# All 128 first products of the product-key stage in rounded parts, with four buffers for the high parts

## The chip, the cores and the metric

One core of a Trainium2 chip runs the whole program. The metric is the device time of one execution in microseconds (us). TensorE (PE) multiplies, VectorE (DVE), ScalarE (ACT) and GpSimd (POOL) do the elementwise work, and SyncE (SP) issues the transfers from memory.

## What is computed

Two blocks follow each other. The first has two layers, each a token mixer and then a product-key layer, and the change is in the product-key layer alone:

```
q = (xf @ wq).reshape(T, 8, 2, 128)             # T = 256 tokens
s = einsum('thcd,ckd->thck', q, subkeys)
sv, si = top_k(s, 16)
cand = sv[:, :, 0, :, None] + sv[:, :, 1, None, :]
cv, ci = top_k(cand, 16)                        # 16 experts a head, out of 16384
gate = softmax(cv)
act = gelu(einsum('cd,ced->ce', xc, u_tab[ec]))
y = einsum('ce,ced->cd', act * gate, v_tab[ec])
```

The kernel does this densely. It forms gelu(x u) for all 16384 experts, multiplies by a gate matrix that is zero where an expert was not chosen, and multiplies by v.

## The kernel before, around the change

The program is one list of instructions for each engine, written out by hand. An engine waits on marks (`at["u split", l, c]` and the like) that another engine has put behind an instruction. The times of the lists come from nothing but these waits.

A layer of the product-key stage runs so:

- **Queries and keys.** `pe_query`, `pe_query_parts` and `pe_keys` form the queries and the scores of the keys in four groups of heads j.
- **The choice.** `dve_choose(l, j)` does the two top-16 searches on VectorE, for two halves of the tokens each, so that there are eight halves a layer. After them come the gates: ScalarE's Exp behind the mark "gate logits", then the mark "chosen".
- **First products.** `pe_stage1(l, c)` multiplies chunk c of u (128 experts by 1024) with x. There are 128 chunks. A chunk is done in one of two ways. In parts (`parted`: the even chunks, and all from `BEFORE` = 62 on), `act_split_u` on ScalarE copies u to a high part in the rounded format fp32r, `split_u` writes the low part u minus high over u, on GpSimd for the chunks below 64 and on VectorE for those from 64 on, and TensorE does 24 products (high with x high, high with x low, low with x high, for 8 slices). Otherwise (31 odd chunks) TensorE does 8 products in plain f32, which the trace records as 16. `act_stage1` then applies gelu and puts the result into one of 64 held places.
- **Gates.** `pe_build(l, n)` forms the gate matrix of 16 tokens by 32 groups from one-hot operands, which VectorE makes in `dve_keys_hot` and `dve_gates_hot` (four f16 operations); `dve_gate` multiplies the gates into the held chunks.
- **Second products.** `pe_stage2(l, c)` multiplies with v, also in parts.

TensorE's order in a layer is: queries and keys, chunk 0 ahead of the last keys, chunks up to `TURNED` - 1, then a wait for "chosen" and six transposes of the chosen experts, then the rest of the first 62 chunks with 16 builds between them, and then 128 rounds of second products, in which the remaining first products are spread. ScalarE's order follows it: gelu of chunk c, then the high part of chunk c + 4. It does the Exp of the gates after the gelu of chunk `TURNED` - 3. GpSimd does the low parts in order of chunks and nothing else at that time.

In the trace, a first product in parts shows as `bank<-xhi,uhi`, `bank<-xlo,uhi` and `bank<-xhi,ring_rounded`, a plain one as `bank<-xT,ring`. The high part is `uhi<-ring` on ACT L114, and the low part `ring_rounded<-ring,uhi` on L124. The f32 places and the rounded places of the ring have the same room.

Of the kernel before, what the change touches and what calls it, by code (L numbers as in the profile page):

```python
# [6 lines left out]
F32 = mybir.dt.float32  # L7
F16 = mybir.dt.float16
F32R = mybir.dt.float32r
# [3 lines left out]
ACT = mybir.ActivationFunctionType  # L13
# [5 lines left out]
PIECE = 4096  # L19
HALF = PIECE // 2  # L20
HELD = 64
TURNED = 32
BEFORE = 62
ROUTED = 48
AHEAD = 110
# [262 lines left out]
def build(nc, d, out):  # L288
    with ExitStack() as ctx:
        def sb(name, cols, dt=F32):  # L290
            return ctx.enter_context(nc.sbuf_tensor(name, [128, cols], dt))
# [4 lines left out]
        at = Marks()  # L296
        P = Tensor(sem("pe_steps"), at)
        V = Vector(sem("dve_steps"), at)
        A = Scalar(sem("act_steps"), at)
        G = Vector(sem("pool_steps"), at)  # L300
# [4 lines left out]
            pass  # L305
        ringr_t = sb("ring_rounded", NSLOT * PIECE, F32R)
        xtok = sb("xtok", 2048)
        xT_t = sb("xT", 2048)
        cst = sb("cst", NC_COLS)
        pp = sb("pp", NP_COLS)  # L310
# [796 lines left out]
        H = ar3(HELD, 256)  # L1107
        pt = [(phi_t[:, i * 256:i * 256 + 256], plo_t[:, i * 256:i * 256 + 256]) for i in range(3)]
        v_hi = [vhi_t[:, i * 1024:i * 1024 + 1024] for i in range(3)]
        u_hi = [uhi_t[:, i * 1024:i * 1024 + 1024].rearrange("p (c a) -> p c a", c=8) for i in range(2)]  # L1110
        xhi, xlo = [t[:, :].rearrange("p (c t) -> p c t", c=8) for t in (xhi_t, xlo_t)]
        Aoh = [ar(1024).bitcast(F16).rearrange("p (t a) -> p t a", t=16) for _ in range(2)]
        Boh = [ar(512).bitcast(F16).rearrange("p (k t b) -> p k t b", k=2, t=16) for _ in range(2)]
# [26 lines left out]
        bU = bank[6:8]  # L1140
# [3 lines left out]

        parted = [c for c in range(128) if c % 2 == 0 or c >= BEFORE]
        turn = {c: i for i, c in enumerate(parted)}

        def u_of(l, c):
            return ring.of("u", l, c // 2)[:, c % 2 * 1024:c % 2 * 1024 + 1024].rearrange("p (c a) -> p c a", c=8)

        def u_low(l, c):
            return ring.rounded(ringr_t, "u", l, c // 2)[:, c % 2 * 1024:c % 2 * 1024 + 1024].rearrange("p (c a) -> p c a", c=8)
# [46 lines left out]
        def pe_stage1(l, c):  # L1202
            P.wait_ge(*at["landed", ("u", l, c // 2)])
            if c >= 2:
                P.wait_ge(*at["gelu", l, c - 2])
            if c in turn:
                P.wait_ge(*at["u split", l, c])
                hi, lo = u_hi[turn[c] % 2], u_low(l, c)
                P.mm(bU[c % 2][:, 0:256], [(w[:, dc, :], x[:, dc, :]) for dc in range(8)
                                           for w, x in ((hi, xhi), (hi, xlo), (lo, xhi))])  # L1210
            else:
                w = u_of(l, c)
                P.mm(bU[c % 2][:, 0:256], [(w[:, dc, :], xT[:, dc, :]) for dc in range(8)])
            P.mark("up", l, c)
            if c % 2:
                ring.back(P, "u", l, c // 2)
# [76 lines left out]
        def pe_peer(l):  # L1293
            after_stage(P, "mix", l)
            for hf in range(2):
                pe_query(l, 0, 1, hf)
            for j in range(1, 4):
                pe_query_parts(l, j, 0)
                pe_keys(l, j - 1)
                pe_query_parts(l, j, 1)  # L1300
            pe_stage1(l, 0)
            pe_keys(l, 3)
            P.mark("routed", l)
            for c in range(1, TURNED):
                pe_stage1(l, c)
            for tk in range(2):
                P.wait_ge(*at["key scores", l, 3])
                P.wait_ge(*at["chosen", l])
                for c in range(3):
                    P.tr(bG[tk][:, c * 128:c * 128 + 128], ea[:, tk, c, :], ident)  # L1310
                P.mark("chosen turned", l, tk)
            for c in range(TURNED, BEFORE - 28):
                pe_stage1(l, c)
            for n in range(16):
                for c in range(BEFORE - 28 + 7 * n // 4, BEFORE - 28 + 7 * (n + 1) // 4):
                    pe_stage1(l, c)
                pe_build(l, n)
            for c in range(128):
                for n in build_at.get(c, ()):
                    pe_build(l, n)  # L1320
                for i in first_at[c]:
                    pe_stage1(l, i)
                if c < 125:
                    pe_stage2(l, c, 0, 1)
                if l and c == AHEAD + 4:
                    pe_context_sum()
            for tk in range(2):
                for c in range(125, 128):
                    pe_stage2(l, c, tk)
            banks.restart()  # L1330
            banks.n = 4
            if l:
                pe_mixer_first()
            else:
                for tk in range(2):
                    to_xT_pe(x3, tk, banks, "peer", l)
                    P.wait_ge(*at["xT got", 0, "peer", l])
                    pe_in_half(l + 1, 2, 0, tk)
            end_stage(P, "P", "peer", l)
# [89 lines left out]
            V.mark("v split", l, c)  # L1429

        def split_u(q, l, c):
            hi = u_hi[turn[c] % 2].bitcast(F32)
            q.wait_ge(*at["u high", l, c])
            q.tt(u_low(l, c), u_of(l, c), hi, SUB, lag=FREE)
            q.mark("u split", l, c)
# [80 lines left out]
            A.mark("gelu", l, c)  # L1516

        def act_split_u(l, c):
            if c not in turn:
                return  # L1520
            A.wait_ge(*at["landed", ("u", l, c // 2)])
            if turn[c] >= 2:
                A.wait_ge(*at["up", l, parted[turn[c] - 2]])
            A.act(u_hi[turn[c] % 2], u_of(l, c), ACT.Copy)
            A.mark("u high", l, c)

        def act_split_query(l, j, hf):
# [14 lines left out]
        def act_key_scores(l, j):  # L1542
            for tk in range(2):
                A.wait_ge(*at["key", l, j, tk])
                A.act(ps_[j][:, tk, :, :], route_banks.of("key", l, j, tk)[:, :].rearrange("p (k t) -> p k t", k=4),
                      ACT.Copy)
                route_banks.back(A, "key", l, j, tk)
            A.mark("key scores", l, j)
# [15 lines left out]
        def act_peer(l):  # L1564
            after_stage(A, "mix", l)
            A.act(xhi, xT, ACT.Copy)
            A.mark("x high", l)
            act_split_query(l, 1, 0)
            act_query(l, 0, 0)
            act_split_query(l, 1, 1)  # L1570
            act_query(l, 0, 1)
            for hf in range(2):
                act_split_query(l, 2, hf)
            for j in range(1, 4):
                act_query(l, j, 0)
                act_key_scores(l, j - 1)
                if j == 1:
                    for hf in range(2):
                        act_split_query(l, 3, hf)
                if j == 3:  # L1580
                    act_split_u(l, 0)
                    act_split_u(l, 2)
                act_query(l, j, 1)
            act_key_scores(l, 3)
            for c in range(TURNED - 2):
                act_stage1(l, c)
                act_split_u(l, c + 4)
            A.wait_ge(*at["gate logits", l])
            A.act(g3, cv, ACT.Exp)
            A.mark("gate exp", l)  # L1590
            for c in range(TURNED - 2, BEFORE):
                act_stage1(l, c)
                if c + 4 < BEFORE:
                    act_split_u(l, c + 4)
                elif c + 2 >= BEFORE:
                    act_split_u(l, c + 2)
                if c == BEFORE - 5:
                    act_split_v(l, 0)
                    act_split_v(l, 1)
            act_split_p(l, 0)  # L1600
            act_split_p(l, 1)
            for c in range(128):
                for i in first_at[c]:
                    act_stage1(l, i)
                    if i + 2 < 128:
                        act_split_u(l, i + 2)
                if c < 126:
                    act_split_p(l, c + 2)
                    act_split_v(l, c + 2)
                if l:  # L1610
                    act_context(c - AHEAD)
            if l:
                act_mixer_first()
            else:
                layer_norm_act(p_mv, banks, "peer", l)
            end_stage(A, "A", "peer", l)
# [3 lines left out]
        def pool_peer(l):  # L1620
            after_stage(G, "mix", l)
            G.cp(keys16, iota)
            G.mark("keys listed", l)
            for j in (2, 3):
                for hf in range(2):
                    split_query(G, l, j, hf)
            for c in parted:
                if c < BEFORE + 2:
                    split_u(G, l, c)
            if l:  # L1630
                pool_context()
            end_stage(G, "G", "peer", l)
# [1686 lines left out]
```

## Time and profile before

| | us |
|---|---|
| median of 3 runs | 3784.51 |
| lowest and highest | 3781.16, 3787.37 |
| the profiled execution's own time | 3779.92 |
| its span in the trace | 3778.1 |
| TensorE busy in the span | 3637.9 |
| VectorE, ScalarE, GpSimd busy | 1917.7, 1146.6, 360.3 |

Times in the trace count from the start of the span. The product-key stage of the first layer begins near 190 us, that of the second 1035 us later. A row of the timeline gives start, length, engine, line, operation, operands and how many instructions were merged into it. A length includes the time for which the instruction was held up after it had begun, so an instruction that is longer than others of its form was held.

### The profile page before, as it was taken

Reading aid. Unit: us, or ns where it says so; the run is one execution under the profiler, and the core shown is the slowest. Engines: PE = TensorE matmul, PEld = TensorE weight load, DVE = VectorE, ACT = ScalarE, POOL = GpSimd, SP = SyncE. Lnnn points to the kernel's source line nnn. Section 1 sums busy time; section 2 is a strip of 40 time slices with the busy share of each in tenths; the row PEclk is TensorE's granted clock in tenths of the full one; section 3 lists DMA queues with packets and bytes.
Section 4 is the critical chain, followed back from the end, with each engine's and each line's share of the span. In section 5 each row is a group of like instructions: output and inputs, shape, how many; then the busy total and the mean of one; then the engine's idle time right before and its main releaser. Section 6 shows DMA issues by size and latency. Waiting matters only on the chain.

```text
span 3778.1 us, 55586 instructions
## 1 busy us (share of the span) xinstructions
PE 3637.9 (96%) x23568; PEld 2589.5 (69%) x23568; DVE 1917.7 (51%) x3415; ACT 1146.6 (30%) x1733; POOL 360.3 (10%) x213
## 2 busy tenths in 40 slices
PE   8999999999999999999999999999899999999997
PEld 7799888888887998888987865767633333333333
DVE  4588576768664885767696333556421111111111
ACT  3243344444532433444445212333210000000011
POOL 0044300000000432000000000212000000000000
PEclk9899999999998999999999999999899999999999
DMA  5544344445446444444454312211489999999996
GB/s 200 211 174 163 135 168 177 160 177 181 169 153 227 164 163 139 158 178 178 175 172 171 133 66 100 90 67 64 163 371 421 427 428 427 427 428 427 428 427 271
DMA packets 81024, 846.24 MB, mean 224 GB/s; under 512 B 8896, under 2 KB 11072, under 8 KB 12512
## 3 DMA queue, kind: packets, MB, share of 16 engines
q1 hardware_dynamic: 80768, 842.60, 56.8%
q8 instruction: 188, 3.08, 0.3%
q14 instruction: 68, 0.56, 0.0%
HBM read 841.52 MB, written 1.05 MB: 223 GB/s over the span
## 4 chain that ended last, share of the span: by engine, by line
PE 83%; DMA 10%; DVE 4%; ACT 2%; issue 1%; POOL 0%; DVEq 0%; ACTq 0%; SPq 0%
PE bank L88 81%; DMA ring<-in_w_gu_dram 10%; ACT arena L114 1%; PE bank L101 1%; DVE arena L124 1%; DVE arena L138 1%; DVE arena L168 0%; DVE arena L156 0%; DVE arena L132 0%; DMA ring<-in_w_inA_dram 0%; ACT L114 0%; DVE arena L144 0%; DVE ring_rounded L124 0%; POOL ring_rounded L124 0%; DVE arena L130 0%
## 5 line engine op out<-in xcount | busy, mean ns | idle before, releaser
L88 PE MATMUL bank<-arena 128*128 128x32 f16 (+7 forms) x8020 | 922.2, 328 | 37.0 <-DVE arena L124 11.9
L88 PEld LDWEIGHTS bank<-arena 128*128 128x128 f16 (+4 forms) x8020 | 502.4, 132 | 451.3 <-issue 335.7
L124 DVE TENSOR_TENSOR arena<-arena 128x512 f16<-128x512 f16 (+6 forms) x768 | 531.9, 719 | 55.8 <-ACT arena L114 40.4
L114 ACT ACTIVATE arena<-bank 128x256 f32<-128x256 f32 (+2 forms) x443 | 203.0, 458 | 1164.3 <-PE bank L88 940.2
L88 PE MATMUL bank<-ring,arena 128*64 128x512 f32 (+1 forms) x1968 | 502.8, 596 | 39.7 <-DMA ring<-in_w_gu_dram 36.2
L88 PE MATMUL bank<-xhi,ring_rounded 128*128 128x256 f32 x1744 | 489.2, 280 | 0.0
L88 PE MATMUL bank<-xhi,uhi 128*128 128x256 f32 x1552 | 453.0, 292 | 6.5 <-DVE ring_rounded L124 5.8
L88 PE MATMUL bank<-xlo,uhi 128*128 128x256 f32 x1552 | 437.1, 282 | 0.0
L88 PEld LDWEIGHTS bank<-ring,arena 128*64 128x64 f32 (+1 forms) x1968 | 170.3, 144 | 361.2 <-issue 281.9
L88 PE MATMUL bank<-vhi,phi 128*128 128x512 f32 x1024 | 408.0, 398 | 2.0 <-DVE ring_rounded L124 2.0
L88 PE MATMUL bank<-vhi,plo 128*128 128x512 f32 x1024 | 403.5, 394 | 0.0
L88 PE MATMUL bank<-ring_rounded,phi 128*128 128x512 f32 x1024 | 402.9, 393 | 0.0
L88 PE MATMUL bank<-xT,ring 128*128 128x256 f32 (+1 forms) x1824 | 371.6, 360 | 14.6 <-DMA ring<-in_w_inA_dram 11.7
L124 DVE TENSOR_TENSOR ring_rounded<-ring,vhi 128x1024 fp32r<-128x1024 f32 x256 | 313.1, 1224 | 129.3 <-ACT vhi L114 129.2
L114 ACT ACTIVATE arena<-arena 128x1024 f32<-128x1024 f32 (+7 forms) x174 | 125.6, 722 | 816.7 <-DVE arena L130 619.7
L88 PE MATMUL bank<-arena,ring 128*128 128x256 f32 (+3 forms) x1568 | 358.9, 388 | 6.6 <-DVE xT L138 3.6
L88 PEld LDWEIGHTS bank<-xT,ring 128*128 128x128 f32 x1824 | 313.7, 191 | 51.4 <-issue 12.3
L88 PEld LDWEIGHTS bank<-xhi,ring_rounded 128*128 128x128 f32 x1744 | 331.3, 190 | 0.0
L88 PEld LDWEIGHTS bank<-arena,ring 128*128 128x128 f32 (+1 forms) x1568 | 256.2, 183 | 95.5 <-issue 64.0
L88 PEld LDWEIGHTS bank<-xhi,uhi 128*128 128x128 f32 x1552 | 293.1, 189 | 11.5 <-issue 7.7
L88 PEld LDWEIGHTS bank<-xlo,uhi 128*128 128x128 f32 x1552 | 293.3, 189 | 3.8
L114 ACT ACTIVATE vhi<-ring 128x1024 fp32r<-128x1024 f32 x256 | 271.5, 1060 | 16.3 <-ACT phi L114 0.7
(144 smaller groups left out, 3216.9 us busy)
## 6 DMA issues: line engine op xcount, KB each, us to landing
ring<-in_w_gu_dram SPq DMA_DIRECT2D x97, 2048.0 KB, 23.8
ring<-in_peer_u_dram SPq DMA_DIRECT2D x128, 1024.0 KB, 6.7
ring<-in_peer_v_dram SPq DMA_DIRECT2D x128, 1024.0 KB, 5.1
arena<-in_w_dn_dram SPq DMA_DIRECT2D x62, 2048.0 KB, 22.4
arena<-in_w_gu_dram SPq DMA_DIRECT2D x43, 2048.0 KB, 22.3
ring<-in_w_hg_dram SPq DMA_DIRECT2D x14, 2048.0 KB, 8.4
ring<-in_w_mod_dram SPq DMA_DIRECT2D x12, 2048.0 KB, 7.8
ring<-in_w_inA_dram SPq DMA_DIRECT2D x8, 2048.0 KB, 7.8
```

Of the source, the lines that this page charges most:

```text
L88: i = self.e.matmul(o, l, r, start=start, stop=stop)
L101: self.e.transpose(o, src, ident[0:n, 0:n]).then_inc(self.sem, 1)
L114: self.e.activation(o, i, f, scale=scale, **kw).then_inc(self.sem, 1)
L124: self.e.tensor_tensor(o, a, b, op).then_inc(self.sem, 1)
L138: self.e.scalar_tensor_tensor(out=o, in0=a, scalar=s, in1=b, op0=o1, op1=o2).then_inc(self.sem, 1)
```

## The change

All chunks below 62 are done in parts, as the others. There are four buffers for high parts instead of two; the two new ones lie in the room of `xT`, whose f32 input is no longer read by the first products. `act_split_u` waits for the chunk four back, and chunks 2 and 3 are split after the last key scores. GpSimd makes the low parts of chunks 0 to 63, 64 a layer instead of 33. `TURNED` goes from 32 to 36, and the first 62 chunks are spread anew: 36 ahead of the wait for the choice, four after it, and 22 between the 16 builds (before: 32, two and 28).

```diff
-TURNED = 32
+TURNED = 36
+        with nc.sbuf_tensor("xT_rounded", [128, 2048], F32R) as xT_r:
+            pass
-        u_hi = [uhi_t[:, i * 1024:i * 1024 + 1024].rearrange("p (c a) -> p c a", c=8) for i in range(2)]
+        u_hi = [t[:, i * 1024:i * 1024 + 1024].rearrange("p (c a) -> p c a", c=8) for t in (uhi_t, xT_r) for i in range(2)]
-        parted = [c for c in range(128) if c % 2 == 0 or c >= BEFORE]
-        turn = {c: i for i, c in enumerate(parted)}
@@ pe_stage1
-            if c in turn:
-                P.wait_ge(*at["u split", l, c])
-                hi, lo = u_hi[turn[c] % 2], u_low(l, c)
-                P.mm(bU[c % 2][:, 0:256], [(w[:, dc, :], x[:, dc, :]) for dc in range(8)
-                                           for w, x in ((hi, xhi), (hi, xlo), (lo, xhi))])
-            else:
-                w = u_of(l, c)
-                P.mm(bU[c % 2][:, 0:256], [(w[:, dc, :], xT[:, dc, :]) for dc in range(8)])
+            P.wait_ge(*at["u split", l, c])
+            hi, lo = u_hi[c % 4], u_low(l, c)
+            P.mm(bU[c % 2][:, 0:256], [(w[:, dc, :], x[:, dc, :]) for dc in range(8)
+                                       for w, x in ((hi, xhi), (hi, xlo), (lo, xhi))])
@@ pe_peer
-            for c in range(TURNED, BEFORE - 28):
+            for c in range(TURNED, BEFORE - 22):
                 pe_stage1(l, c)
             for n in range(16):
-                for c in range(BEFORE - 28 + 7 * n // 4, BEFORE - 28 + 7 * (n + 1) // 4):
+                for c in range(BEFORE - 22 + 11 * n // 8, BEFORE - 22 + 11 * (n + 1) // 8):
                     pe_stage1(l, c)
                 pe_build(l, n)
@@ split_u
-            hi = u_hi[turn[c] % 2].bitcast(F32)
+            hi = u_hi[c % 4].bitcast(F32)
@@ act_split_u
-            if c not in turn:
-                return
-            if turn[c] >= 2:
-                A.wait_ge(*at["up", l, parted[turn[c] - 2]])
-            A.act(u_hi[turn[c] % 2], u_of(l, c), ACT.Copy)
+            A.wait_ge(*(at["up", l, c - 4] if c >= 4 else at["x split", l]))
+            A.act(u_hi[c % 4], u_of(l, c), ACT.Copy)
@@ act_peer
                     act_split_u(l, 0)
-                    act_split_u(l, 2)
+                    act_split_u(l, 1)
                 act_query(l, j, 1)
             act_key_scores(l, 3)
+            act_split_u(l, 2)
+            act_split_u(l, 3)
...
-                if c + 4 < BEFORE:
+                if c + 4 < BEFORE + 2:
                     act_split_u(l, c + 4)
-                elif c + 2 >= BEFORE:
-                    act_split_u(l, c + 2)
@@ pool_peer
-            for c in parted:
-                if c < BEFORE + 2:
-                    split_u(G, l, c)
+            for c in range(BEFORE + 2):
+                split_u(G, l, c)
```

## Rows read from the trace of the kernel before

**Rows 1.** The page: the chain that ended last, by line.

```profile
PE bank L88 81%; DMA ring<-in_w_gu_dram 10%; ACT arena L114 1%; PE bank L101 1%; DVE arena L124 1%; DVE arena L138 1%; DVE arena L168 0%; DVE arena L156 0%; DVE arena L132 0%; DMA ring<-in_w_inA_dram 0%; ACT L114 0%; DVE arena L144 0%; DVE ring_rounded L124 0%; POOL ring_rounded L124 0%; DVE arena L130 0%
```

**Rows 2.** Windows: length, then each engine's busy time, clock, DMA share, GB/s.

```profile
245.55:343.30 97.75, 97.75 (x618) 91.08 (x617) 92.30 (x362) 33.73 (x52) 37.95 (x16) 1.00 0.50 172
343.30:458.78 115.48, 115.10 (x1168) 107.63 (x1166) 74.12 (x90) 32.21 (x52) 43.96 (x16) 1.00 0.43 147
...
1280.10:1377.80 97.70, 97.70 (x618) 91.08 (x617) 92.21 (x362) 33.73 (x52) 37.92 (x16) 1.00 0.50 172
```

**Rows 3.** Timeline of TensorE, first layer: first products, the transposes, the second products.

```profile
245.55 3.62 PE L88 MATMUL bank<-xT,ring 128*128 128x256 f32 x16
...
251.60 0.28 PE L88 MATMUL bank<-xlo,uhi 128*128 128x256 f32 x1
251.72 0.28 PE L88 MATMUL bank<-xhi,ring_rounded 128*128 128x256 f32 x1
...
343.30 0.82 PE L101 MATMUL bank<-cst,arena 128*128 128x128 f32 x6
...
458.78 0.39 PE L88 MATMUL bank<-vhi,phi 128*128 128x512 f32 x1
```

**Rows 4.** The instructions on `uhi`: least, median and longest time in ns.

```profile
L114 ACT ACTIVATE uhi<-ring x194: 1057/1060/1064, 236.1 to 1875.5; 128x1024 fp32r<-128x1024 f32 x194
...
L124 POOL TENSOR_TENSOR ring_rounded<-ring,uhi x66: 2353/2380/3319, 237.2 to 1487.9; 128x1024 fp32r<-128x1024 f32 x66
```

**Rows 5.** Timeline of GpSimd: low parts of chunks 12 and 38.

```profile
272.51 2.67 POOL L124 TENSOR_TENSOR ring_rounded<-ring,uhi 128x1024 fp32r<-128x1024 f32 x1 [3.73 <-ACT uhi L114]
...
354.87 3.32 POOL L124 TENSOR_TENSOR ring_rounded<-ring,uhi 128x1024 fp32r<-128x1024 f32 x1 [3.92 <-ACT uhi L114]
```

**Rows 6.** Timeline of VectorE: two of the choice's f32 operations beside GpSimd's.

```profile
272.27 3.47 DVE L124 TENSOR_TENSOR arena<-arena 128x512 f32<-128x512 f32 x2
```

**Rows 7.** Timeline of VectorE: a half's start, the last half, the choice's end.

```profile
246.28 0.49 DVE L186 MAX8 arena<-arena 128x8 f32<-128x128 f32 x2
...
310.82 1.83 DVE L144 CAST arena<-arena 128x64 f32<-128x64 uint32 x1
...
317.22 1.91 DVE L130 TENSOR_SCALAR arena<-arena 128x32 uint32<-128x32 uint32 x2
...
323.12 0.49 DVE L186 MAX8 arena<-arena 128x8 f32<-128x128 f32 x2
...
328.06 0.20 DVE L144 CAST arena<-arena 128x64 f32<-128x64 uint32 x1
...
332.82 0.40 DVE L130 TENSOR_SCALAR arena<-arena 128x32 uint32<-128x32 uint32 x2
...
333.49 1.29 DVE L124 TENSOR_TENSOR arena<-arena,cst 128x512 f32<-128x512 f32 x2
...
337.21 1.04 DVE L144 COPY arena<-arena 128x16 f32<-128x16 f32 x1
...
340.38 0.42 DVE L124 TENSOR_TENSOR arena<-arena 128x256 f32<-128x256 f32 x1
```

**Rows 8.** Timeline of VectorE: from the chosen experts into the builds.

```profile
345.08 1.23 DVE L144 CAST arena<-arena 128x512 f16<-128x512 f32 x3
...
354.75 4.51 DVE L124 TENSOR_TENSOR arena<-arena 128x2048 f16<-128x2048 f16 x4
...
380.64 0.69 DVE L138 SCALAR_TENSOR_TENSOR arena<-bank,arena 128x512 f32<-128x512 f32 x1
381.25 2.35 DVE L124 TENSOR_TENSOR arena<-arena 128x2048 f16<-128x2048 f16 x4
```

**Rows 9.** Timeline of ScalarE: what follows at once on the last key scores.

```profile
246.37 1.28 ACT L114 ACT_TABLE_LOAD   x1
247.66 0.38 ACT L114 ACTIVATE arena<-bank 128x256 f32<-128x256 f32 x1
```

**Rows 10.** Window of TensorE alone: the first product after an idle 2.9 us; busy, clock.

```profile
464.60:469.00 4.40, 4.40 (x25) 0.63 0.01 4
```

## The prediction

> **What bounds the kernel now.** I read the chain that ended last first: 81% of it is products of TensorE [rows 1]. So time is saved only where TensorE gets less to do, and lost wherever it must wait. The windows of the product-key stage come next [rows 2]. From 245.55 to 343.30 us TensorE is busy in all of 97.75 us, and it waits only 0.38 us of the 115.48 us after that. VectorE is busy 92.30 of the 97.75, nearly as full, and GpSimd 37.95. The second layer's window is the same to 0.1 us, so I work out one layer and double it. The third thing to see is who waits in the middle: the transposes of the chosen experts start at 343.30 [rows 3], and VectorE's last operation of the choice ended at 340.38 + 0.42 = 340.80 [rows 7]. The choice is ready 2.5 us ahead of TensorE. VectorE is thus no bound today, but a close second.
>
> **TensorE's part.** Products in rounded parts start 0.12 us apart [rows 3], so a chunk takes 24 x 0.12 = 2.88 us. The window to 343.30 holds chunks 1 to 31, 15 in parts and 16 plain: (97.75 - 15 x 2.88)/16 = 3.41 us for a plain one [rows 2]. Turning 31 plain chunks into parts saves 31 x 0.53 = 16.4 us a layer, which is the whole gain there can be.
>
> **ScalarE and the first chunks.** ScalarE gets 31 more copies of 1.06 us [rows 4], 33 us a layer beside a busy time of 33.73 in 97.75 [rows 2]; they lie under the products. Chunk 2's copy moves behind the key scores, which end when the next entry begins, at 246.37 [rows 9]: copy to 247.5, low part on GpSimd (2.36) to 249.9. Both copies also come ahead of ScalarE's table load (1.28) and gelu 0 (0.38), for which chunk 2 waits: 246.4 + 2 x 1.1 + 1.28 + 0.38 = 250.2. Chunk 1 starts at 245.55 and ends at 248.4, so TensorE waits 1.8 us. At 2.88 a chunk, chunk 35 then ends at 250.2 + 34 x 2.88 = 348.1, if GpSimd keeps up.
>
> **GpSimd keeps up.** A low part takes about 2.36 us when nothing holds it (2.353 least, 2.380 median) [rows 4]. TensorE asks for one each 2.88 us. The high part of chunk c + 4 is ready some 1.6 us after product c (gelu 0.38, copy 1.06), the low part 2.4 us later, and the product begins 8.64 us after product c: 4.6 us to spare. GpSimd is now busy 82% of the time instead of 39%, and this is where the cost lies.
>
> **What GpSimd does to VectorE.** In [rows 6] two f32 operations take 3.47 us where two like them take 1.29 [rows 7]. A low part had begun at 272.51 and took 2.67 [rows 5]: it first waited for the running operation of VectorE, then the next of VectorE waited for all of it. In the builds likewise: four f16 operations take 2.35 us alone, but 4.51 when a low part begins at 354.87, itself stretched to 3.32 [rows 5, 8]. So they exclude each other, whole instruction by whole instruction, and take turns when both want in. The small operations are held too: a cast takes 1.83 us where another takes 0.20, two scalar operations 1.91 where two others take 0.40, the copy 1.04 [rows 7]. MAX8 and its kind, the reductions, and the operation with an input from a bank I did not find held anywhere.
>
> The Trainium skill, page "SBUF — State Buffer", section "SBUF: two separate sides", calls the pair of ports that the two engines share an exclusive lock, taken for the whole instruction by whichever starts first. The trace agrees, but shows more: the waiting engine gets it next. Read alone, the page leaves open that VectorE's queued operations keep it, and then each section below would cost one wait and the time would be that of the first rival.
>
> **The choice, half by half.** A free half lasts 337.21 - 323.12 = 14.09 us [rows 7]. It is 4.94 us of searches, a cast and an addition (0.96), 3.80 of searches, three small operations (0.67), four two-input ones (2.41) and reductions (1.31). With GpSimd at 2.36 of each 2.88 us, an operation that arrives at random waits 0.82 x 1.18 = 0.97 us. Behind it a hole of 0.52 us is left. The cast and the addition begin in it (in some cases not: 1.2 us for the section). The three small operations fit; the four of 0.60 us each do not, because GpSimd's next request is there before each ends: 4 x 2.36. A half costs 14.09 + 1.2 + 0.97 + 9.4 = 25.7 us. The first of the six halves after 246.28 [rows 7] meets a GpSimd still behind and working without holes, so all nine operations wait: 14.1 + 3.6 + 15.4 = 33.1. The halves then end at 279.4, 305.1 and 330.8.
>
> ScalarE's queue stops at the Exp, behind the copy for chunk 37, so GpSimd's last low part there runs from 343.9 to 346.3. The fourth half ends near 349.4, the last two are free: 377.6. The end of the choice takes 340.80 - 337.21 = 3.6, less 0.84 for the copy that was held: 2.75. "Chosen" comes at 380.3, and TensorE has waited since 348.1: **32 us**. Gelu 34 and the copy for chunk 38 are queued behind the Exp, which costs nothing more, since TensorE stands at the choice anyway.
>
> **The builds.** From the casts on, 1.8 us after the transposes start (343.30 to 345.08), VectorE needs 2 us (three casts in 1.23, one operation of 0.7), then sixteen rounds of 0.61 + 2.34, and two low parts of v of 1.2: 51.6 us [rows 8]. GpSimd has 26 low parts left, 61.4 us. A build takes TensorE (115.48 - 15 x 3.41 - 17 x 2.88 - 0.6)/16 = 0.92 us [rows 2], so its own work would be 26 x 2.88 + 16 x 0.92 + 5.8 = 95 us. All but the 16 x 0.61 (input from a bank) excludes GpSimd. With half of that overlapped, the last two low parts after the last one-hots, and 0.5 us for the lower clock at the start, the last round ends at 382.6 + 51.6 + 61.4 - 5 - 4.7 = 486. Its one-hots are there 1.2 us earlier; a build (0.9) and chunks 62 and 63 (5.8) put the first second product at 491.5, against 458.78 before [rows 3]. VectorE and GpSimd bound this stretch, by 15 us over TensorE. Behind it, low parts are VectorE's as before, and nothing changes; the four buffers remove no wait I can see there.
>
> **The sum.** From 245.55 the stretch took 213.2 us and will take 246.0: 32.8 more. Twice that is 66 us. On the profiled execution's 3779.9 that gives 3846. The median of the runs is 4.6 us above that execution, so 3850. An idle TensorE restarts at a lower clock: after 2.9 us idle it showed 0.63, between 1.2 and 2.4 GHz, and 24 products took 4.4 us instead of 2.88 [rows 10]. That is 1.5 us a layer, inside the rounding, as VectorE is the bound there.
>
> **Bounds.** If two of the f32 operations slip through per hole, a half costs 20 us, six end at 363, and the wait is 18 us; with full overlap in the builds 5 less: 2 x (32.8 - 14 - 5) = 28, 3812. If all nine operations wait in each half (33 us), the choice comes 10 us later; with no overlap in the builds 10 more: 3890. The forecast's own range is 3812 to 3890.
>
> **Rivals.**
> 1. *Faster: VectorE loses at most one wait a section.* A half then costs 16.0, the six end at 342.3 and the choice at 345.0, before TensorE's 348.1. If the builds stay TensorE's, the second products start at 348.1 + 0.6 + 95.4 = 444.1, 14.7 earlier, 29 for both layers: 3755. For it: beside the 16 low parts of the window the choice now loses only 6.4 us in all (six halves take 337.21 - 246.28 = 90.9 against 6 x 14.09). Against it: that was at 39% of GpSimd, and [rows 6] shows turns. It decides where a half costs under 17 us. Chance 0.07.
> 2. *Same: the choice is in time, but the builds are bound by the shared access.* From 350, 51.6 + 61.4 - 14.5 and 6.6 end at 455, 4 us early; with small losses 3775 to 3790. Chance 0.05.
> 3. *All nine operations of each half wait, as GpSimd never catches up.* Taking turns with an operation of 0.55 makes a cycle 2.91, more than 2.88; if it also holds up the products, TensorE slows ahead of the choice. Against it: such cycles are four in a half, 0.03 us too long each, and 4.6 us are spare. What is lost there is also taken off the wait for the choice, so only a much slower half brings this about. This ends in the upper part of the range, 3860 to 3890. Chance 0.13, and 0.75 for the forecast.
>
> So slower has 0.88. About 0.2% is what a measurement can tell from no change; faster beyond it has 0.07. The range 3800 to 3888 leaves out the fast rivals and a little at either end.
>
> **What would show it.** Chunks of 2.88 us in one run from chunk 2 on. TensorE idle near 32 us before the transposes, released by VectorE's choice. Groups of four two-input operations at about 12 us in each half while GpSimd works, and at 2.4 after it stops. Sixteen builds some 6 us apart, GpSimd or VectorE releasing TensorE. If the transposes follow chunk 35 at once, the steps on the shared access are wrong, and the time is under 3790.

## The result, and the profile after

| | before | after |
|---|---|---|
| median of four runs, us | 3782.84 | 3846.80 |
| lowest and highest | 3779.97, 3787.37 | 3844.08, 3848.02 |
| the profiled execution's own time | 3779.92 | 3848.02 |
| its span | 3778.1 | 3846.2 |

The change makes the kernel slower: the ratio is 1.0167, with an interval of 1.0149 to 1.0185. In the median it is 64.0 us.

The page of the kernel after, its first part and the chain that ended last, by line. TensorE was busy for 3637.9 us before; it now works 14.5 us less and the kernel is longer. Products are 66% of the chain instead of 81% [rows 1], and operations of VectorE (L124, L192, L186, L144) have come into it.

```profile
PE 3623.4 (94%) x24064; PEld 2597.3 (68%) x24064; DVE 2048.9 (53%) x3415; ACT 1212.1 (32%) x1795; POOL 530.3 (14%) x275
...
PE bank L88 66%; DMA ring<-in_w_gu_dram 12%; DVE arena L124 8%; DVE arena L192 2%; ACT arena L114 1%; DVE arena L186 1%; DVE arena L144 1%; DVE arena L138 1%; PE bank L101 1%; DVE arena L198 1%; DVE arena L130 1%; DVE arena L150 1%; DVE arena L156 0%; DVE arena L168 0%; DVE arena L132 0%
```

The view of waits, kernel after, TensorE from 230 to 1000 us, which holds the first layer's stage: total, times, longest. 28.5 us are one wait ahead of the transposes, and 11.1 us are eight short ones between the builds.

```profile
PE bank L101 <- DVE arena L124: 28.5, 1, 28.5
PE bank L88 <- DVE arena L124: 11.1, 8, 2.1
PE bank L88 <- DVE ring_rounded L124: 2.8, 1, 2.8
PE bank L88 <- ACT arena L114: 1.8, 1, 1.8
```

TensorE's timeline after: the last key scores of the first layer, the start of chunk 2, the transposes and the first second product, and the last key scores of the second layer.

```profile
243.04 1.95 PE L88 MATMUL bank<-pp,arena 128*128 128x128 f32 x16
...
249.66 0.36 PE L88 MATMUL bank<-xhi,xT_rounded 128*128 128x256 f32 x1 [1.83 <-ACT arena L114]
...
375.44 1.54 PE L101 MATMUL bank<-cst,arena 128*128 128x128 f32 x6 [28.52 <-DVE arena L124]
...
487.20 0.40 PE L88 MATMUL bank<-vhi,phi 128*128 128x512 f32 x1
...
1315.23 1.95 PE L88 MATMUL bank<-pp,arena 128*128 128x128 f32 x16
```

Windows after: from chunk 1 to the transposes, from there to the second products, the first 6 us behind the wait, and from the second products of the first layer to the last key scores of the second.

```profile
244.74:375.44 130.70, 100.36 (x843) 99.98 (x841) 127.93 (x362) 56.24 (x76) 94.13 (x36) 0.91 0.44 153
375.44:487.20 111.76, 100.54 (x1190) 98.64 (x1191) 103.60 (x90) 42.63 (x60) 72.70 (x26) 0.96 0.36 124
375.44:381.40 5.96, 5.96 (x28) 5.96 (x29) 4.88 (x4) 2.80 (x4) 4.44 (x2) 0.50 0.00 0
487.20:1315.23 828.03, 814.79 (x6398) 704.63 (x6397) 555.49 (x872) 360.76 (x535) 23.29 (x7) 0.98 0.46 171
```

I call the *stretch* of a layer the time from its last entry of key scores to its first second product. Before it is 215.01 us in both layers (243.77 to 458.78 in the first). After it is 487.20 - 243.04 = 244.16 and 1561.37 - 1315.23 = 246.14. Together that is 60.3 us more. What is left of the 68.1 by which the spans differ, the *rest*, is 7.8 us: the stage begins 0.7 earlier, and the fourth window takes 8.5 more than the 819.55 of before. Run e7 below is about that.

Inside the choice the cost can be read off operation by operation. VectorE's timeline after: starts of halves, and one half's middle.

```profile
276.43 0.49 DVE L186 MAX8 arena<-arena 128x8 f32<-128x128 f32 x2
...
299.06 0.49 DVE L186 MAX8 arena<-arena 128x8 f32<-128x128 f32 x2
...
309.92 1.27 DVE L130 TENSOR_SCALAR arena<-arena 128x32 uint32<-128x32 uint32 x2
311.23 0.20 DVE L144 CAST arena<-arena 128x64 f32<-128x64 uint32 x1
311.46 3.51 DVE L124 TENSOR_TENSOR arena<-arena,cst 128x512 f32<-128x512 f32 x2
314.89 5.69 DVE L124 TENSOR_TENSOR arena<-arena 128x512 f32<-128x512 f32 x2
...
321.81 0.49 DVE L186 MAX8 arena<-arena 128x8 f32<-128x128 f32 x2
...
344.72 0.49 DVE L186 MAX8 arena<-arena 128x8 f32<-128x128 f32 x2
...
358.81 0.49 DVE L186 MAX8 arena<-arena 128x8 f32<-128x128 f32 x2
```

GpSimd's timeline after, the same time. The bracket is its idle time ahead.

```profile
308.54 2.40 POOL L124 TENSOR_TENSOR ring_rounded<-ring,uhi 128x1024 fp32r<-128x1024 f32 x1 [0.19 <-ACT uhi L114]
311.48 5.76 POOL L124 TENSOR_TENSOR ring_rounded<-ring,xT_rounded 128x1024 fp32r<-128x1024 f32 x2 [0.54 <-ACT xT_rounded L114]
317.20 5.66 POOL L124 TENSOR_TENSOR ring_rounded<-ring,uhi 128x1024 fp32r<-128x1024 f32 x2
```

Two f32 operations take 1.29 us alone [rows 7]. Here the first pair takes 3.51, one wait, and the second 5.69, two waits: each waiting operation is held some 2.2 us. GpSimd's operations start 2.86 us apart where it idles nowhere, (317.20 - 311.48)/2: each stands behind one VectorE operation of about 0.6 and then works for about 2.3. The first of the four slips into GpSimd's hole of 0.54 us, so three are held and not four. The two scalar operations at 309.92 take 1.27 instead of 0.40, the first cast of a half takes 0.9 to 1.2 us more than its 0.20, and with 2.2 and 4.4 for the f32 operations that is the 8.5 to 8.8 us by which a half is longer. A half takes 22.6 to 22.9 us (299.06 - 276.43, 321.81 - 299.06, 344.72 - 321.81), and 358.81 - 344.72 = 14.09, the free value, once GpSimd has nothing to do. The first half beside GpSimd is longer, 276.43 - 245.60 = 30.8: all nine of its shared operations are held there.

### The profile page after: what moved, and what is told of

It reads as the page before. It is cut to its first block, busy times and chain, and to the rows that moved or that the text cites. A ratio compares the mean times of both kernels' runs of the same rounds, so it can differ in the third digit from the quotient of the medians.

```text
span 3846.2 us, 56760 instructions
## 1 busy us (share of the span) xinstructions
PE 3623.4 (94%) x24064; PEld 2597.3 (68%) x24064; DVE 2048.9 (53%) x3415; ACT 1212.1 (32%) x1795; POOL 530.3 (14%) x275
## 4 chain that ended last, share of the span: by engine, by line
PE 68%; DVE 18%; DMA 12%; ACT 2%; issue 1%; POOL 0%; DVEq 0%; ACTq 0%; SPq 0%
PE bank L88 66%; DMA ring<-in_w_gu_dram 12%; DVE arena L124 8%; DVE arena L192 2%; ACT arena L114 1%; DVE arena L186 1%; DVE arena L144 1%; DVE arena L138 1%; PE bank L101 1%; DVE arena L198 1%; DVE arena L130 1%; DVE arena L150 1%; DVE arena L156 0%; DVE arena L168 0%; DVE arena L132 0%
## 5 line engine op out<-in xcount | busy, mean ns | idle before, releaser
L124 DVE TENSOR_TENSOR arena<-arena 128x512 f16<-128x512 f16 (+6 forms) x768 | 621.4, 835 | 53.3 <-ACT arena L114 38.1
L88 PE MATMUL bank<-xhi,ring_rounded 128*128 128x256 f32 x2240 | 633.0, 283 | 0.0
L88 PEld LDWEIGHTS bank<-xhi,ring_rounded 128*128 128x128 f32 x2240 | 428.1, 191 | 0.0
L124 DVE TENSOR_TENSOR ring_rounded<-ring,vhi 128x1024 fp32r<-128x1024 f32 x256 | 317.0, 1239 | 129.3 <-ACT vhi L114 129.3
L88 PE MATMUL bank<-xhi,uhi 128*128 128x256 f32 x1024 | 296.8, 290 | 5.7 <-DVE ring_rounded L124 5.7
L88 PE MATMUL bank<-xhi,xT_rounded 128*128 128x256 f32 x1024 | 292.7, 286 | 3.7 <-ACT arena L114 3.7
L88 PE MATMUL bank<-xlo,uhi 128*128 128x256 f32 x1024 | 291.4, 285 | 0.0
L88 PE MATMUL bank<-xlo,xT_rounded 128*128 128x256 f32 x1024 | 289.9, 283 | 0.0
L88 PEld LDWEIGHTS bank<-vhi,plo 128*128 128x128 f32 x1024 | 192.2, 188 | 46.5
L88 PEld LDWEIGHTS bank<-vhi,phi 128*128 128x128 f32 x1024 | 192.4, 188 | 41.3 <-DVE ring_rounded L124 3.2
```

The costliest lines, as they stand in the source:

```text
L88: i = self.e.matmul(o, l, r, start=start, stop=stop)
L124: self.e.tensor_tensor(o, a, b, op).then_inc(self.sem, 1)
```

## The experiments

All times are medians. *Wait 1* is TensorE's wait ahead of the transposes in the first layer, *wait 2* the sum of its other waits from 230 to 1000 us, without those for chunk 2 and for the first v (2.8 to 3.1 us in every kernel); in before they are 0 and 0.4. Stretches are those of the two layers.

| run | time, us | before, same chip | ratio, interval | wait 1, 2 | stretches | rest |
|---|---|---|---|---|---|---|
| after | 3846.80 | 3782.84 | 1.0167 [1.0149, 1.0185] | 28.5, 11.1 | 244.2, 246.1 | +7.8 |
| e1_memset_low | 3749.69 | 3779.91 | 0.9923 [0.9905, 0.9940] | 0, 0 | 198.6, 198.6 | +1.4 |
| e2_two_lows | 3833.56 | 3779.91 | 1.0147 [1.0130, 1.0164] | 24.7, 9.4 | 237.8, 237.8 | +4.8 |
| e3_twice_pool | 3876.14 | 3779.91 | 1.0259 [1.0242, 1.0276] | 23.6, 12.6 | 257.8, 260.1 | +6.9 |
| e4_late_pool | 3804.73 | 3779.91 | 1.0071 [1.0053, 1.0088] | 0, 11.1 | 220.8, 220.6 | +11.6 |
| e5_choice_only | 3812.97 | 3783.11 | 1.0076 [1.0060, 1.0091] | 28.5, 0 | 230.0, 230.0 | +2.8 |
| v1_late_dve | 3774.77 | 3783.11 | 0.9977 [0.9967, 0.9987] | 0, 1.4 | 207.4, 207.4 | +12.8 |
| v2_mix | 3771.22 | 3783.11 | 0.9970 [0.9959, 0.9980] | 4.3, 0 | 208.3, 208.5 | -6.4 |
| v3_mix20 | 3768.55 | 3780.71 | 0.9968 [0.9956, 0.9980] | 0.4, 1.1 | 204.3, 204.3 | +9.6 |
| e6_shift_3 | 3782.41 | 3780.71 | 1.0004 [0.9995, 1.0013] | 0, 0.4 | 215.0, 215.0 | +4.6 |
| e7_shift_6 | 3789.53 | 3780.71 | 1.0025 [1.0014, 1.0037] | 0, 0.4 | 215.0, 215.0 | +9.3 |

**e1_memset_low** is after, with GpSimd filling the low parts with zeros, so the low parts' share of the products is left out there.

```diff
@@ split_u
-            q.tt(u_low(l, c), u_of(l, c), hi, SUB, lag=FREE)
+            if q is G:
+                q.memset(u_low(l, c).bitcast(F32), 0.0, lag=FREE)
+            else:
+                q.tt(u_low(l, c), u_of(l, c), hi, SUB, lag=FREE)
```

> The changed kernel, but GpSimd fills the low parts with zeros (one write, no input) instead of subtracting; the low parts' values are left out. TensorE's and ScalarE's lists are those of the changed kernel. Theory (GpSimd's two-input operation and VectorE's take turns at a shared access): the two-input operations of the choice are not held, or only for a short fill; a half of the choice costs 14 to 17 us, the choice is ready before TensorE comes (348 us), the builds go at TensorE's pace, and the time is 3755 to 3768. Rival (the new order, the fuller ScalarE list or the later wait for the choice cost the time, GpSimd's operation itself does not): 3840 to 3850 again.

It came 5 us under the range, and everything that GpSimd's two-input operations cost is gone: TensorE waits for the first v (2.9, as before) and at chunk 2. The view of waits of e1, from 230 to 1000 us:

```profile
PE bank L88 <- DVE ring_rounded L124: 2.9, 1, 2.9
PE bank L88 <- ACT arena L114: 1.9, 1, 1.9
```

The stretch is 215.01 - 198.64 = 16.4 us shorter than before in each layer. That this is the 31 x 0.53 of the prediction is partly luck: TensorE's busy time falls by 17.8 us (214.63 to 196.79, in the rows of the section on the prediction), which is 0.58 for each of the 31 chunks, and TensorE waits 1.9 for chunk 2 where it waited 0.4 in all before. GpSimd's time for a chunk falls with the form too (2.36 to 0.96 us), so e1 by itself does not tell holding from plain load; its timelines do. The first fence is VectorE's, the second GpSimd's, and they overlap in time (309.20 to 310.16 lies inside 309.06 to 310.35) with neither held. In the choice of e1 no two-input operation is held; two scalar operations take 0.47 to 0.95 us instead of 0.40, and a half takes 14.2 to 14.8.

```profile
309.06 1.29 DVE L124 TENSOR_TENSOR arena<-arena 128x512 f32<-128x512 f32 x2
```

```profile
309.20 0.96 POOL L162 MEMSET ring_rounded<- 128x1024 f32 x1 [1.87 <-ACT xT_rounded L114]
```

**e2_two_lows** is after with each of GpSimd's low parts as two operations of 512 columns.

```diff
@@ split_u
-            q.tt(u_low(l, c), u_of(l, c), hi, SUB, lag=FREE)
+            for k in ((0, 4), (4, 8)) if q is G else ((0, 8),):
+                dc = slice(*k)
+                q.tt(u_low(l, c)[:, dc, :], u_of(l, c)[:, dc, :], hi[:, dc, :], SUB, lag=FREE)
```

> The changed kernel, each GpSimd low part done as two instructions of 512 columns. Theory of turns: a held operation of VectorE waits for 1.2 us instead of 2.3, so a half costs about 18.5 instead of 22.8 us; but 36 low parts of 2.45 and six halves with 4.1 us of shared operations make 112 us in the 101 us that TensorE needs, so it still waits 10 us or more instead of 28.5. The builds stay bound by the sum. About 3815 to 3828. Rival (each GpSimd instruction that collides costs a fixed amount, so that their number counts): slower than 3847, near 3870. Rival (only the total of GpSimd's work counts): 3847 within 5.

A half takes 23.6 us, not 18.5, and the time is 5 us above the range. VectorE's timeline of e2, two pairs of one half and the cast and addition of the next, and below it GpSimd's:

```profile
308.06 3.42 DVE L124 TENSOR_TENSOR arena<-arena,cst 128x512 f32<-128x512 f32 x2
311.41 3.48 DVE L124 TENSOR_TENSOR arena<-arena 128x512 f32<-128x512 f32 x2
...
321.06 1.31 DVE L144 CAST arena<-arena 128x64 f32<-128x64 uint32 x1
322.40 1.72 DVE L124 TENSOR_TENSOR arena<-arena 128x512 f32<-128x512 f32 x1
```

```profile
312.59 5.96 POOL L124 TENSOR_TENSOR ring_rounded<-ring,xT_rounded 128x512 fp32r<-128x512 f32 x4
```

Each hold is half as long, (3.42 - 1.29)/2 = 1.1 us, but all four operations are held, and the small ones too (the cast takes 1.31 us instead of 0.20), for GpSimd idles nowhere in these halves. Nine holds of about 1.1 us make 14.1 + 9.5 = 23.6. This tells the exclusion by whole operations from a slowing in proportion: what matters is how often VectorE must hand over, times the length of the other's operation. Still, e2 loses some 10 us less than after (53.7 us over before, against 64.0). Its first half takes 269.04 - 245.46 = 23.6 us where that of after takes 30.8, since nine holds of 1.1 stand against holds of 2.2 us; the later halves give back some 3.4 us of this. So the choice is done 3.8 us sooner, as the two waits ahead of the transposes show (24.7 and 28.5).

**e3_twice_pool** is the kernel before with a second pass of GpSimd over each low part, which multiplies it by ones. TensorE's work is as before.

```diff
@@ split_u
             q.tt(u_low(l, c), u_of(l, c), hi, SUB, lag=FREE)
+            if q is G:
+                low = u_low(l, c).bitcast(F32)
+                q.tt(u_low(l, c), low, bc(ones, 1, 8), MUL)
```

> The kernel before, but each GpSimd low part is multiplied by ones once more in place, so GpSimd is busy about 75% of the time instead of 39% and nothing else changes (TensorE keeps its plain products). Theory of turns: a half of the choice costs 19 to 22 us instead of 15, TensorE waits 15 to 30 us for the choice in each layer, and the builds get a few us longer: 3815 to 3855. Rival (the loss came with the products in parts, the order or ScalarE's copies): 3783 within 5, since a low part is ready 3 us before it is needed even with the second operation.

GpSimd alone, with none of the change's other edits, brings both waits. The view of waits of e3, from 230 to 1000 us:

```profile
PE bank L101 <- DVE arena L124: 23.6, 1, 23.6
PE bank L88 <- DVE arena L124: 7.2, 2, 4.6
PE bank L88 <- POOL ring_rounded L124: 5.4, 3, 2.3
```

Of the 12.6 us of its wait 2, 5.4 are waits for GpSimd's low parts themselves. It cost more than I expected, 21 us above the range. The halves were 19 to 24 us long, near those of after, although only every second chunk calls GpSimd: its operations come in pairs, and the second is always pending when the first ends. With the gain of after (16.4 a layer) missing, e3 is the slowest of all.

**e4_late_pool** keeps the choice of before: chunks below 32 as before, all from 32 on in parts, low parts by GpSimd, four high buffers. **e5_choice_only** is the other half: after, with the low parts of chunks 42 to 63 made by VectorE between the builds.

```diff
@@ e4_late_pool, against before
-        parted = [c for c in range(128) if c % 2 == 0 or c >= BEFORE]
+        parted = [c for c in range(128) if c % 2 == 0 or c >= TURNED]
@@ e5_choice_only, against after: dve_peer, then pool_peer
+                for c in range(BEFORE - 22 + 11 * n // 8 + 2, BEFORE - 22 + 11 * (n + 1) // 8 + 2):
+                    split_u(V, l, c)
-            for c in range(BEFORE + 2):
+            for c in range(BEFORE - 22 + 2):
                 split_u(G, l, c)
```

> The kernel before up to the wait for the choice (32 chunks, every other in parts), and all chunks from 32 on in parts, with four high buffers and their low parts by GpSimd: the change in the builds alone. TensorE has 8 us a layer less to do. Theory: VectorE's 51.6 us and GpSimd's some 28 low parts (66 us) exclude each other but for 5 us, so the stretch ends at about 345 + 51.6 + 66 - 5 + 5.5 = 463 instead of 458.8: 3783 to 3800. Rival (the builds are harmless, the choice alone bears the loss): 3767 within 4.

> The changed kernel with VectorE making the low parts of chunks 42 to 63, so that GpSimd is silent in the builds and only the choice meets it. Theory: the wait for the choice stays 28.5 us a layer, and TensorE's 11 us of waits in the builds go: 3847 less 22, 3820 to 3830. Rival (the builds wait because they begin late or because VectorE has too much to do, not because of GpSimd): 3845 or more.

Each has one of the two waits and nothing of the other. Of the ranges set for them, e4 came 5 us above and e5 7 us below. The waits of e4, then of e5, from 230 to 1000 us:

```profile
PE bank L88 <- DVE arena L124: 11.1, 3, 7.6
PE bank L88 <- DVE ring_rounded L124: 2.9, 1, 2.9
```

```profile
PE bank L101 <- DVE arena L124: 28.5, 1, 28.5
PE bank L88 <- DVE ring_rounded L124: 2.9, 1, 2.9
PE bank L88 <- ACT arena L114: 1.8, 1, 1.8
```

So the builds are a second cost of their own, and not the echo of the late choice. In e5 TensorE is busy in the whole of the window from the transposes to the second products, 97.57 of 97.57 us, though VectorE has 22 low parts more to make there:

```profile
376.26:473.83 97.57, 97.57 (x1190) 96.85 (x1191) 85.43 (x112) 42.65 (x60) 10.28 (x4) 0.97 0.41 142
```

A low part costs VectorE 1.2 us (1.214 to 1.219 in e5, 22 of them). What it costs VectorE when GpSimd makes it, VectorE's and GpSimd's timelines of after show in the builds: four f16 operations, 2.35 us alone [rows 8], take 6.61 beside two low parts, which is 2.1 us of holds for each.

```profile
421.22 6.61 DVE L124 TENSOR_TENSOR arena<-arena 128x2048 f16<-128x2048 f16 x4
```

```profile
421.34 5.88 POOL L124 TENSOR_TENSOR ring_rounded<-ring,xT_rounded 128x1024 fp32r<-128x1024 f32 x2 [1.71 <-ACT xT_rounded L114]
```

**v1_late_dve, v2_mix and v3_mix20** use this. All give VectorE the late low parts. v1 has chunks from 32 on in parts (low parts from 36 on VectorE's), v2 from 16 on and v3 from 20 on (low parts from 44 on VectorE's, `TURNED` = 40). The diff is v3's, against before, cut to its core:

```diff
-TURNED = 32
+TURNED = 40
+PLAIN = 20
+FIRST = 42
-        parted = [c for c in range(128) if c % 2 == 0 or c >= BEFORE]
+        parted = [c for c in range(128) if c % 2 == 0 or c >= PLAIN]
@@ dve_peer, in the round of build n
+                for c in range(FIRST + (BEFORE - FIRST) * n // 16 + 2, FIRST + (BEFORE - FIRST) * (n + 1) // 16 + 2):
+                    split_u(V, l, c)
@@ pool_peer
             for c in parted:
-                if c < BEFORE + 2:
+                if c < 44:
                     split_u(G, l, c)
```

> Up to the wait for the choice as the kernel before (32 chunks, every other in parts); all chunks from 32 on in parts, low parts of chunks below 36 by GpSimd, of 36 to 63 by VectorE. Theory: GpSimd is silent in the builds, so VectorE needs 51.6 + 28 x 1.15 = 84 us there against TensorE's 106, nothing waits, and 15 chunks of 3.41 become 2.88: 8 us a layer, 16 in all, 3765 (3760 to 3770). Rival (VectorE comes too late with low parts between the one-hots, or the loss in the builds has another cause than GpSimd): 3780 or more, with waits of TensorE on VectorE before first products.

> As the run beside it, but in parts from chunk 16 on, and 40 chunks ahead of the wait for the choice instead of 32. Theory: halves of the choice cost 15 us up to 293 us and 22.8 (as in the changed kernel's trace) after it, so the choice is ready at about 362 us, when TensorE comes too: 0 to 4 us of waiting. VectorE then needs 51.6 + 20 x 1.15 = 75 us against TensorE's 84. Saved: 23 x 0.53 = 12.2 less the wait, 8 to 12 us a layer: 3756 to 3768. Rival (with GpSimd at full rate for 24 chunks the choice comes later than that): a wait over 8 us and 3775 or more.

> Parts from chunk 20 on, the choice with 20 chunks in f32 before it, low parts by GpSimd up to chunk 43 and by VectorE after. Theory: a first product in parts saves 0.53 us of TensorE's time; the choice is ready at about 356 us, before TensorE comes to it at about 363, so that nothing is waited for there. The stretch from the keys to the first second product then takes 202 to 203 us against 213.3 before (11.1 us less), both layers together 22 less: 3761 to 3768. Rival: the halves of the choice take longer than by VectorE's own work again, the wait for the choice is over 4 us and the stretch 206 or more: 3771 or more.

All three are faster than before, by 0.2 to 0.3%, with intervals that leave out 1. All three came in above their ranges, by 5, 3 and 1 us. v3's choice comes 0.4 us late (v2's 4.3). The waits of v3, from 230 to 1000 us:

```profile
PE bank L90 <- DVE ring_rounded L126: 2.9, 1, 2.9
PE bank L90 <- DVE arena L126: 1.1, 1, 1.1
PE bank L103 <- DVE arena L126: 0.4, 1, 0.4
```

Its stretches are 10.7 us shorter each, where 21 x 0.53 = 11.1 were expected. The kernel gains 12.2 us in the median, and not 21: the stretches behave, and the rest does not. In the profiled run of v3 the window between the layers' stages takes 3.8 us more than before, and what follows the second one's stretch 6.4 more. In v1 too, 15.2 us less in the stretches gave 8.3 in the median.

**e6_shift_3 and e7_shift_6** ask what the rest is. They are before, with three or six unused f32 products of 128x256 at the start of the first layer's product-key stage, and nothing else.

```diff
+            if l == 0:
+                P.mm(bU[0][:, 0:256], [(xT[:, 0, 0:128], xT[:, 0, :])] * 6)
```

> The kernel before with three more 128x256 products in f32 at the start of the first product-key stage, whose result is not used: 1.3 us of TensorE's work. Theory: what the time changes besides the stretches comes of where the second layer's mixer falls against the changes of the granted clock, so that a shift of 1.3 us moves the time by anything from -8 to +13 us. Rival: the time moves by the 1.3 us, to within 2 us (3783 to 3787).

> The kernel before with six more such products: 2.6 us of TensorE's work. Theory: as with three, a change by anything from -8 to +13 us, and another one than with three. Rival: 2.6 us more, to within 2 us (3784 to 3788).

With three, the rival held: 1.7 us more, which is inside the noise. With six it did not: 8.8 us more, interval 5.3 to 14, for about 2.6 us of work. The theory allowed anything from 8 us less to 13 more, so what e7 shows is that the rival is wrong there, and not more. The window from the first layer's second products to the second layer's last key scores, for before and below it for e7:

```profile
458.78:1278.33 819.55, 806.66 (x6399) 697.82 (x6398) 555.44 (x872) 360.92 (x535) 23.34 (x7) 0.99 0.47 173
```

```profile
461.03:1287.80 826.77, 814.71 (x6399) 704.62 (x6398) 555.27 (x872) 360.72 (x535) 23.27 (x7) 0.98 0.47 172
```

The same 6399 products take 7.2 us longer, with 8.1 us more of busy time, at a lower granted clock (0.98 for 0.99). Most of it lies in the second layer's mixer. A window there, for before and below it for e7 (the granted clock is the third figure from the end):

```profile
1151.00:1191.00 40.00, 36.86 (x465) 31.72 (x466) 18.75 (x46) 10.69 (x19) 0.00 (x0) 0.74 0.71 271
```

```profile
1150.00:1200.00 50.00, 45.83 (x553) 39.68 (x553) 20.10 (x50) 15.15 (x24) 0.00 (x0) 0.69 0.66 252
```

Before, TensorE is at the lower level, 1.2 GHz, for 20.4 us in all from 1151 to 1191 us. In e7 it is there for 30.7 us between 1157 and 1199, and for 3.4 each at 1052 and 1117. In after the window between the stages takes 828.03 us, 8.5 more than before, with 27.3 us at the lower level from 1184 to 1225 and 3.4 each at 1142 and 1255: the same picture. So the lower clock is where the time goes. That it comes from where the mixer falls in time is argued, from e7's edit, and not shown. These windows are of one execution each, and executions of one kernel differ as much: v2's profiled run took 3760.36 us, with 6.4 us less in the rest, and its other seven runs 3770.50 to 3775.66.

## Why the prediction was right, and where it was off

3850 was predicted, and 3846.8 measured; the kernel is slower by the mechanism that was named. Point by point:

- **TensorE's gain** (16.4 us a layer): right to 1.4 us. The term was 31 x 0.53, from 24 x 0.12 = 2.88 for a chunk in parts. Chunks in parts that follow each other start 2.82 to 2.88 us apart in e1 and after, 2.855 in the mean, and TensorE's busy time falls by 17.8 us in e1. Chunk 2's wait hides this: the net of both is the 16.4 by which e1's stretches are shorter.
- **Chunk 2 waits 1.8 us**: 1.83.
- **GpSimd keeps up**: right ahead of the choice. The first window's idle time, 130.70 - 100.36 = 30.34 us, is the 28.52 and the 1.83 and nothing else.
- **They exclude each other, whole instruction by whole instruction, and take turns**: right, and shown by e1 (no two-input operation on GpSimd, no two-input operation of VectorE held), e2 (half the length, nearly twice the holds) and e3 (GpSimd's work alone does it). The Trainium skill, page "SBUF — State Buffer", section "SBUF: two separate sides", has the lock, and the trace agrees; that the engine that waits gets it next is the trace's alone, in the 5.69 us of two operations that take 1.29 alone.
- **A half costs 25.7 us, the first 33.1**: the mechanism right, the size off. The term was "4 x 2.36". Only three of the four are held, 2.2 us each, as the first slips through the hole. The halves took 22.6 to 22.9 and the first 276.43 - 245.60 = 30.8. The two free ones took 14.1, as predicted.
- **The wait for the choice, 32 us**: 28.5. The first three halves were to end at 330.8 and ended at 321.81, 9.0 us early. The fourth gave 4.3 of it back: 18.6 was predicted, as GpSimd was said to stop near 346, but it took 22.9, since at 9 us less all of it still fell beside GpSimd. The transposes came 4.9 early (375.44 for 380.3), and TensorE was ready 1.2 early (346.92 for 348.1): 32.2 - 4.9 + 1.2 = 28.5.
- **The builds, 15 us over TensorE**: right in size. From the transposes to the second products 111.2 us were predicted (380.3 to 491.5), and it took 111.76. By the same window TensorE's list alone takes 97.57 in e5, so GpSimd's low parts cost 14.2 here: 11.1 us of waits for VectorE, as was said, and 3.0 more of busy time for the same products.
- **The lower clock after the idle time** was put at 0.5 us in the builds and 1.5 in all, "inside the rounding", as VectorE was the bound. This term was too small, and VectorE's bound does not hide it. The rows are the stretches of before, e1, e5 and after, each from its own trace:

```profile
243.77:458.78 215.01, 214.63 (x1801) 200.49 (x1799) 168.20 (x455) 66.53 (x105) 81.91 (x31) 1.00 0.47 160
```

```profile
237.97:436.61 198.64, 196.79 (x2048) 195.89 (x2047) 141.43 (x453) 99.45 (x136) 59.67 (x62) 1.00 0.50 174
```

```profile
243.87:473.83 229.96, 199.63 (x2048) 198.53 (x2047) 215.04 (x477) 99.51 (x136) 104.39 (x40) 0.93 0.43 150
```

```profile
243.04:487.20 244.16, 202.60 (x2048) 200.33 (x2047) 233.23 (x455) 99.47 (x136) 166.83 (x62) 0.93 0.40 141
```

The same 2048 products are 196.79 us of busy time at a clock of 1.00 in e1, 199.63 in e5 and 202.60 in after. So the first layer adds up: -16.4 + 28.5 + 11.1 + 5.8 = 29.0 of the 29.15 measured. Of the 5.8, 3.0 is the work behind the wait (5.96 us at 0.50), and some 1.7 is a piece of 3.4 us at the lower level from 429.5 on; for the last 1.1 I have no row. In the second layer the same two terms are larger, 12.4 us of waits in the builds and 6.6 of clock, and the stretch is 2.0 us longer.
- **The sum**: the two stretches were to cost 65.6 us and cost 60.3. The difference was made up by 8.5 us between them that the prediction did not have at all. It took for granted that what lies outside the stage keeps its time. It also added 4.6 us for the median over the profiled execution, where the four runs before give 2.9. So part of the closeness is luck: 60.3 on the measured 3782.8 is 3843.1.
- **Rival 1** (a half under 17 us) fell by the halves; **rival 2** by the 28.5 us; **rival 3** (all nine operations held in every half) came true in the first half of after alone, where the prediction had it too; in e2, with shorter operations, it holds for every half until GpSimd stops.

What stays open: why the clock falls for longer in the mixer of one program than in that of another with the same instructions there. e7 differs from before in nothing but 2.6 us of work far ahead of it, so the mixer's own work does not decide it alone.

## What to carry to other kernels

An idle GpSimd is not free: price each of its two-input operations as a hold of nearly its length (2.2 of 2.36 us here) for the operation of VectorE that stands behind it, casts and scalar operations included, and ask whether VectorE ends up ahead of TensorE's next wait. Here VectorE was 2.5 us early, and a low part of 1.2 us on VectorE itself was the cheaper one wherever VectorE had room. When a gain of 10 us is measured as 8 or 12, look at the same window in both traces before doubting the step: the rest of the kernel moves by as much.

## What the runs showed of the hardware that was not expected

- Splitting GpSimd's operation in two halves each hold, but leaves no hole: a half takes 23.6 us against 22.8. The kernel gains some 10 us all the same, as the first half, where all nine operations are held in both, falls from 30.8 to 23.6.
- A fill with zeros on GpSimd (128x1024, 0.96 us) runs beside VectorE's two-input operations and holds none. Two scalar operations take up to 0.95 us beside it, instead of 0.40.
- 2.6 us of added work on TensorE cost 8.8 us in the median, and 1.3 us cost 1.7, which is inside the noise.
- After 28.5 us of idle time TensorE's first 5.96 us went at 0.50, 1.2 GHz. With later pieces at that level it cost 5.8 us of a stretch of 244.
